# Choosing product-key experts on VectorE: the first eight from a table of 64 sums, and key scores read from PSUM

## The edit

Three things change. The first eight experts come from the 64 sums of the eight largest scores of each half, since none of the eight largest sums can need a score ranked ninth or lower; the ninth to sixteenth scores, all 256 sums and the second eight experts follow. In the first batch the lookup compares with 8 positions instead of 16. ScalarE's copy of the key scores goes: VectorE reads them in PSUM, where they move to the free halves of banks 6 and 7, and TensorE no longer waits for the copy before it spreads x.

```diff
--- before.py
+++ after.py
@@ -124,11 +124,11 @@
         x_wide = sb("x_wide", [P, GROUPS, QUARTER])
         query_sb = sb("query_sb", [P, ROUNDS, 2 * NKEYS])
         query_T = sb("query_T", [P, ROUNDS, 2, P])
-        scores = sb("scores", [P, ROUNDS, 2, NKEYS])
         scores_left = sb("scores_left", [P, 2, NKEYS])
         top1 = sb("top1", [P, 2, TOPK])
         top1_at = sb("top1_at", [P, 2, TOPK], u32)
         pairs = sb("pairs", [P, TOPK * TOPK])
+        first_pairs = sb("first_pairs", [P, EARLY * EARLY])
         pairs_left = sb("pairs_left", [P, TOPK * TOPK])
         best = sb("best", [P, ROUNDS, TOPK])
         pos = sb("pos", [P, TOPK], u32)
@@ -181,7 +181,7 @@
         mix_sum_ps = [bank(2, 0, 1), bank(1, 0, 1)]
         ffn_T_ps, ffn_sum_ps, wide_ps = bank(5, 0, 2, P), bank(6, 0, 1), psum[:, 0:4, 0:QUARTER]
         query_ps, query_T_ps = [bank(4, 0, 2 * NKEYS), bank(5, 0, 2 * NKEYS)], [bank(6, 0, 2, P), bank(7, 0, 2, P)]
-        key_ps = [bank(0, 0, 2, NKEYS), bank(1, 0, 2, NKEYS)]
+        key_ps = [bank(6, 2 * P, 2, NKEYS), bank(7, 2 * P, 2, NKEYS)]
         end_ps, end_sum_ps = bank(2, 0, QUARTER), bank(3, 0, 1)
 
         loaded = [sem(f"loaded{s}") for s in range(RING)]
@@ -210,8 +210,8 @@
             sem, ("mixed", "ffn_gained", "ffn_turned", "ffn_T_ready", "ffn_squared", "ffn_summed", "ffn_rooted",
                   "ffn_rstd_ready"))
         widened, wide_ready = map(sem, ("widened", "wide_ready"))
-        query_copied, query_turned, query_ready, keys_scored, scores_ready = map(
-            sem, ("query_copied", "query_turned", "query_ready", "keys_scored", "scores_ready"))
+        query_copied, query_turned, query_ready, keys_scored = map(
+            sem, ("query_copied", "query_turned", "query_ready", "keys_scored"))
         topk_step, experts_ready, late_ready, peak_ready, gates_ready, dot_ready, gelu_ready, spread_ready = map(
             sem, ("topk_step", "experts_ready", "late_ready", "peak_ready", "gates_ready", "dot_ready", "gelu_ready",
                   "spread_ready"))
@@ -405,8 +405,6 @@
                 act.activation(query_sb[:, r, :], query_ps[r], ACT.Copy, scale=ffn_rstd).then_inc(query_copied, 1)
                 act.wait_ge(query_turned, r + 1)
                 act.activation(query_T[:, r], query_T_ps[r], ACT.Copy).then_inc(query_ready, 1)
-                act.wait_ge(keys_scored, r + 1)
-                act.activation(scores[:, r], key_ps[r], ACT.Copy).then_inc(scores_ready, 1)
 
             def gate_round(r):
 
@@ -548,13 +546,18 @@
                 done.then_inc(topk_step, 1)
                 return taken[0]
 
-            def best_keys(r):
-
-                values = scores[:, r]
+            def first_keys(r):
+
+                values = key_ps[r]
                 first = [step(dve.max(top1[:, h, 0:8], values[:, h, :])) for h in range(2)]
                 for h in range(2):
                     dve.wait_ge(topk_step, first[h])
-                    step(dve.max_index(top1_at[:, h, 0:8], top1[:, h, 0:8], values[:, h, :]))
+                    last = step(dve.max_index(top1_at[:, h, 0:8], top1[:, h, 0:8], values[:, h, :]))
+                dve.wait_ge(topk_step, last)
+
+            def other_keys(r):
+
+                values = key_ps[r]
                 rest = [step(dve.match_replace(scores_left[:, h, :], top1[:, h, 0:8], values[:, h, :], LOWEST))
                         for h in range(2)]
                 second = []
@@ -566,30 +569,38 @@
                     last = step(dve.max_index(top1_at[:, h, 8:16], top1[:, h, 8:16], scores_left[:, h, :]))
                 dve.wait_ge(topk_step, last)
 
-            def best_pairs(r, part, values):
-
+            def add_pairs(target, n):
+
+                link(dve.tensor_tensor(target.rearrange("p (a b) -> p a b", b=n),
+                                       top1[:, 0, 0:n].unsqueeze(2).to_broadcast([P, n, n]),
+                                       top1[:, 1, 0:n].unsqueeze(1).to_broadcast([P, n, n]), ALU.add))
+
+            def best_pairs(r, part, values, n):
+
+                shift = 3 if n == EARLY else 4
                 link(dve.max(best[:, r, part], values))
                 link(dve.max_index(pos[:, part], best[:, r, part], values))
-                dve.tensor_scalar(pos_ab[:, 0, part], pos[:, part], 4, None, ALU.logical_shift_right)
-                link(dve.tensor_scalar(pos_ab[:, 1, part], pos[:, part], TOPK - 1, None, ALU.bitwise_and))
-                link(dve.tensor_tensor(lookup[:, :, part, :], iota[:, :].unsqueeze(1).unsqueeze(1).to_broadcast(
-                    [P, 2, EARLY, TOPK]), pos_ab[:, :, part].unsqueeze(3).to_broadcast([P, 2, EARLY, TOPK]), ALU.is_equal))
-                link(dve.tensor_tensor(lookup[:, :, part, :], lookup[:, :, part, :],
-                                       top1_at[:, :, :].unsqueeze(2).to_broadcast([P, 2, EARLY, TOPK]), ALU.mult))
-                link(dve.reduce_sum(picked[:, :, part], lookup[:, :, part, :], AX.X))
+                dve.tensor_scalar(pos_ab[:, 0, part], pos[:, part], shift, None, ALU.logical_shift_right)
+                link(dve.tensor_scalar(pos_ab[:, 1, part], pos[:, part], n - 1, None, ALU.bitwise_and))
+                found = lookup[:, :, part, 0:n]
+                link(dve.tensor_tensor(found, iota[:, 0:n].unsqueeze(1).unsqueeze(1).to_broadcast(
+                    [P, 2, EARLY, n]), pos_ab[:, :, part].unsqueeze(3).to_broadcast([P, 2, EARLY, n]), ALU.is_equal))
+                link(dve.tensor_tensor(found, found,
+                                       top1_at[:, :, 0:n].unsqueeze(2).to_broadcast([P, 2, EARLY, n]), ALU.mult))
+                link(dve.reduce_sum(picked[:, :, part], found, AX.X))
                 dve.scalar_tensor_tensor(expert[:, r, part], picked[:, 0, part], float(NKEYS), picked[:, 1, part],
                                          ALU.mult, ALU.add).then_inc(experts_ready, 1)
 
             def choose(r):
 
-                dve.wait_ge(scores_ready, r + 1)
-                best_keys(r)
-                link(dve.tensor_tensor(pairs[:, :].rearrange("p (a b) -> p a b", b=TOPK),
-                                       top1[:, 0, :].unsqueeze(2).to_broadcast([P, TOPK, TOPK]),
-                                       top1[:, 1, :].unsqueeze(1).to_broadcast([P, TOPK, TOPK]), ALU.add))
-                best_pairs(r, slice(0, EARLY), pairs[:, :])
+                dve.wait_ge(keys_scored, r + 1)
+                first_keys(r)
+                add_pairs(first_pairs[:, :], EARLY)
+                best_pairs(r, slice(0, EARLY), first_pairs[:, :], EARLY)
+                other_keys(r)
+                add_pairs(pairs[:, :], TOPK)
                 link(dve.match_replace(pairs_left[:, :], best[:, r, 0:EARLY], pairs[:, :], LOWEST))
-                best_pairs(r, slice(EARLY, TOPK), pairs_left[:, :])
+                best_pairs(r, slice(EARLY, TOPK), pairs_left[:, :], TOPK)
                 dve.tensor_scalar(neg_peak[:, r:r + 1], best[:, r, 0:1], -1.0, None, ALU.mult).then_inc(peak_ready, 1)
 
             def share(r):
@@ -831,7 +842,6 @@
             score_keys(0)
             query_units(1, range(KC // 2 + 1))
 
-            pe.wait_ge(scores_ready, 1)
             for c in range(GROUPS):
                 group = slice(c * OWN, (c + 1) * OWN)
                 done = pe.matmul(wide_ps[:, c, :], same[group, :], x_gained[group, :], start=True, stop=True)
```

## The computation

```python
qry = (xc @ w_query).reshape(PEER_CHUNK, PEER_HEADS, PEER_DKEY)
s1 = einsum("chd,hnd->chn", qry[..., :half], sub_keys1)      # 128 scores of each half
s2 = einsum("chd,hnd->chn", qry[..., half:], sub_keys2)
v1, i1 = top_k(s1, 16)
v2, i2 = top_k(s2, 16)
cand = (v1[..., :, None] + v2[..., None, :])                 # 256 sums
top_s, pos = top_k(cand, 16)                                 # 16 experts
eidx = take_along_axis(i1[..., :, None] * 128 + i2[..., None, :], pos)
g = softmax(top_s)
u = expert_down[eidx]; act = gelu(einsum("chkd,cd->chk", u, xc))
vv = expert_up[eidx];  out = einsum("chkd,chk->cd", vv, g * act)
```

## Baseline

| | before |
|---|---|
| time, median of 3 runs | 199.67 us (199.24 to 199.75) |
| the profiled execution's own time | 199.81 us |
| its span, slowest core (all cores) | 198.0 us (193.6 to 198.0) |
| busy share of the span: PE, DVE, ACT, POOL | 51%, 44%, 20%, 26% |
| DMA moved, mean rate | 61.31 MB, 310 GB/s |
| expert gathers; stream and other loads: share of 16 engines' span | 50.6%; 42.3% |
| chain that ended last | DMA 71% (experts 43%, stream 24%, late rows 4%), PE 19% |

### Its profile

One profiled execution on the slowest core, in us unless ns is written; L12 is line 12 of the kernel. 1 busy time (PEld: TensorE's weight loads), 2 busy tenths in 40 slices (PEclk: granted clock), 3 DMA queues, 4 the chain that ended last, 5 costly groups with the idle time before them and its releaser, 6 DMA issues.

```text
span 198.0 us, 2107 instructions; the slowest of 8 cores (193.6 to 198.0 us)
## 1 busy us (share of the span) xinstructions
PE 101.5 (51%) x810; PEld 50.4 (25%) x810; DVE 86.5 (44%) x211; ACT 40.1 (20%) x72; POOL 50.8 (26%) x45
## 2 busy tenths in 40 slices
PE   0099999999883847933036000774223332133062
PEld 0079988733430314201013000121001111001011
DVE  1278461003172100981441898874353453428401
ACT  2476262214211302131004003000000000001301
POOL 1004314000000000060524323253443534527400
PEclk9999999999997585665555555555555555555555
DMA  4999999999999999989999999999999999996850
GB/s 104 312 286 351 343 325 344 340 347 329 275 314 360 324 356 330 322 324 280 301 338 361 324 339 344 354 329 351 344 346 341 348 343 341 324 300 238 233 193 26
DMA packets 13170, 61.31 MB, mean 310 GB/s; under 512 B 1604, under 2 KB 1860, under 8 KB 9576
## 3 DMA queue, kind: packets, MB, share of 16 engines
q0 software_dynamic: 5184, 33.56, 50.6%
q1 hardware_dynamic: 7832, 27.60, 42.3%
q10 hardware_dynamic: 144, 0.01, 0.1%
HBM read 61.04 MB, written 0.13 MB: 309 GB/s over the span
## 4 chain that ended last, share of the span: by engine, by line
DMA 71%; PE 19%; issue 4%; POOL 3%; DVE 1%; POOLq 1%; SPq 0%; ACT 0%; DVEq 0%
DMA ring<-in_experts,expert 43%; DMA ring<-in_stream 24%; PE psum L655 4%; DMA ring<-in_experts,late_rows 4%; PE psum L670 3%; PE psum L710 2%; PE psum L712 2%; PE psum L711 2%; PE psum L680 1%; PE psum L678 1%; PE psum L679 1%; POOL ring L321 1%; POOL ring L316 1%; POOLq L62 1%; PE psum L699 1%
## 5 line engine op out<-in xcount | busy, mean ns | idle before, releaser
L655 PE MATMUL psum<-ring,spread 128*32 128x256 f32 x256 | 31.4, 634 | 69.1 <-DVE spread L615 61.6
L306 POOL DMA_INDIRECT ring<-in_experts,expert x28 | 33.2, 1187 | 100.4 <-DVE expert L580 51.5
L608 DVE SCALAR_TENSOR_TENSOR ring<-ring,x_wide 128x1024 f32<-128x1024 f32 x32 | 38.7, 1223 | 32.9 <-DMA ring<-in_experts,expert 32.9
L655 PEld LDWEIGHTS psum<-ring,spread 128*32 128x32 f32 x256 | 9.2, 156 | 90.7 <-DVE spread L615 73.4
L420 ACT ACTIVATE gelu<-dots,stats 128x2 f32<-128x2 f32 x16 | 4.7, 296 | 75.4 <-DVE ring L608 75.4
L655 PE MATMUL psum<-ring,ffn_T 128*32 128x256 f32 x128 | 14.4, 582 | 6.8 <-DMA ring<-in_stream 6.5
L251 POOL TENSOR_TENSOR lo<-ring,hi 128x1024 fp32r<-128x1024 f32 x3 | 7.2, 2395 | 25.1 <-ACT hi L340 25.1
L670 PE MATMUL psum<-h_T,ring 128*128 128x256 f32 x16 | 5.7, 532 | 10.2 <-DMA ring<-in_stream 10.2
L554 DVE MAX8 top<-scores 128x8 f32<-128x128 f32 x4 | 1.0, 285 | 17.9 <-ACT scores L409 17.9
L340 ACT ACTIVATE hi<-ring 128x1024 fp32r<-128x1024 f32 x7 | 7.4, 1057 | 5.2 <-PE psum L680 3.4
L655 PEld LDWEIGHTS psum<-ring,ffn_T 128*32 128x32 f32 x128 | 4.3, 146 | 15.1 <-DMA ring<-in_stream 13.5
(11 more groups left out here) (155 smaller groups left out, 143.9 us busy)
## 6 DMA issues: line engine op xcount, KB each, us to landing
ring<-in_stream SPq DMA_DIRECT2D x48, 512.0 KB, 18.0
x_T<-in_all_T SPq DMA_DIRECT2D x2, 512.0 KB, 6.9
squares_keys<-in_keys SPq DMA_DIRECT2D x2, 512.0 KB, 18.9
ring<-in_experts,expert POOLq DMA_INDIRECT x28, 11.6
x_own<-in_residual SPq DMA_DIRECT2D x1, 128.0 KB, 17.4
ring<-in_experts,late_rows POOLq DMA_INDIRECT x8, 7.7
out_x<-x_att SPq DMA_DIRECT2D x1, 128.0 KB, 1.7
mask<-in_hidden SPq DMA_DIRECT2D x1, 64.0 KB, 11.5
```

What stands on the lines that cost most here:

```text
L306: pool.indirect_dma_start(ring[:, 2 * home(g):2 * home(g) + 2, :].rearrange("p a d -> p (a d)"), None, experts, bass.IndirectOffsetOnAxis( ...
L608: dve.scalar_tensor_tensor(down_of(g), down_of(g), 1.0, x_wide[:, :, :].rearrange("p c n -> p (c n)"), ALU.mult, ALU.mult, accum_out=dots[ ...
L655: done = pe.matmul(target[c * OWN:(c + 1) * OWN, :], left, rows[:, c * QUARTER:(c + 1) * QUARTER], start=start, stop=stop)
```

## A guess before measuring

The prediction took the DMA engines to bound the kernel; experts some 3 us earlier would fill idle DMA time, gaining 0.6 to 1.2 us, likeliest 0.85, hence 198.8 us, 198.0 to 199.7 in 8 of 10 cases.

## Measured

Run time went down by 0.65%.

The changed kernel took 197.98 us (median of 5 runs, 197.95 to 198.54) against 199.67 us before (199.24 to 199.75, 5 runs). The two medians lie 1.69 us apart. The ratio estimated from the runs, which is used from here on, is 0.9935, with a 95% interval of 0.991 to 0.996: about 1.3 us faster, between 0.8 and 1.8 us. On a kernel of 199.67 us that is 198.4 us.

The account below looks back on a forecast made before the run.

Parts of the forecast that it names:

- What bounds the stretch: Where the change acts, DMA bounds; a shorter choice of experts pays only as far as DMA runs dry before the gathers.
- The 3 us on VectorE: Round 0's choice: copy 0.42 us, second eight 1.5 us, smaller operations about 1.1 us; first experts some 3 us earlier.
- The price set aside for reading PSUM: In VectorE's choice, an extra add and a slower read of PSUM may cost 0.2 us.
- The size of the hole: Idle DMA as the stream runs out: 0.58 us on core 7, 1.98 us on core 1; gain 0.6 to 1.2 us.
- Round 1 and the rest: Round 1's experts come about 15 us before their gathers; only VectorE's relief counts, worth nothing while DMA is full.
- The way to end slower: Earlier gathers delay the last stream units, the second round's scores and the slowest core's landings: about 200.6 us; slower 0.08.

## Review

### Why the prediction was right, and where its size was short

**The main cause.** The change makes the kernel faster because it starts the first expert gather 2.83 us earlier (3.67 us after the key scores instead of 6.50), while the last of the weight stream still flows, and so closes a stretch in which the DMA engines ran dry (the hole). In the mean of the cores 1.28 us of idle DMA from 84 to 96 us became 0.17 us, and the time fell to 0.9935 of what it was, by about 1.3 us. With the whole change in place and only the gathers held until 6.72 us after the scores, 0.22 us later than before, the ratio to the kernel before was 1.000 (0.9978 to 1.0021); held until 9.56 us, 1.0122.

**The time.** The prediction said 198.8 us, 198.0 to 199.7 us in 8 of 10 cases. The ratio gives 198.4 us, inside that range; the median of 197.98 us lies 0.02 us below it. Way and cause came as forecast, the gain was larger than the likeliest one.

**What bounds the stretch: right.** The prediction held that DMA bounds the kernel and that VectorE's choice pays only as far as DMA would otherwise stand idle. A kernel that takes round 0's first eight expert numbers straight from the positions of the best scores of each half (so other rows are gathered) starts its first gather 2.10 us earlier yet, and its ratio stayed at 0.9935 (0.9917 to 0.9954): once the hole is closed, earlier experts brought no gain that could be measured.

**The 3 us on VectorE: right.** It was put together from the copy (0.42 us), the second eight moved behind (1.5 us) and smaller operations (1.1 us), 3 us in all, less 0.2 us for the added work. Measured: 2.83 us. The copy's part was 0.39 us in the kernel before with only the copy and TensorE's wait for it left out. From the add of the sums to the writing of the experts it took 3.10 us before (81.34 to 84.44 us on core 7) and 2.10 us after (80.15 to 82.25 us on core 3), so the smaller operations gave 1.0 us; the rest, 1.4 us, is the second eight. The operations shrank as the sum assumed: 0.42 us for 256 elements became 0.23 for 64 (the add) and 0.29 for 128 (the lookup). The price set aside for reading PSUM wasn't there: VectorE's search over 128 scores took 0.29 us from PSUM and 0.28 us from SBUF, its two first maxima 0.50 and 0.49 us. These are the rows of before (core 7), and then those of after (core 3):

```profile
78.87 0.49 DVE L554 MAX8 top<-scores 128x8 f32<-128x128 f32 x2 [13.19 <-ACT scores L409]
...
79.33 0.28 DVE L557 FIND_INDEX8 top_at<-top,scores 128x8 uint32<-128x128 f32 x1
```

```profile
79.09 0.50 DVE L552 MAX8 top<-psum 128x8 f32<-128x128 f32 x2 [13.38 <-PE psum L818]
...
79.83 0.29 DVE L555 FIND_INDEX8 top_at<-top,psum 128x8 uint32<-128x128 f32 x1
```

The Trainium skill, VectorE: DVE Perf Modes (Why PSUM operands drop a tier), says that a PSUM operand in fp32 is held to the plain rate; these rows fit it if the read from SBUF ran at the plain rate too, as it was no faster.

**The size of the hole: short.** This term was mis-sized. The prediction took the idle time of two stretches of 2 us, 0.58 us on core 7, the slowest of the traced execution, and 1.98 us on core 1, and 0.85 us as likeliest; the gain was about 1.3 us (0.8 to 1.8 us). Two things in how it was read can make it short. First, it leaned on the slowest core of one execution. Which core ends last changes (core 7 in the trace of before, core 3 after, with 198.0 and 196.2 us), and the mean of the eight spans fell from 196.1 to 194.6 us, by 1.5 us; the mean hole, which shrank by 1.11 us, was the better guide. Second, it read idle time from the DMA share alone. These two windows of core 7 before, of 6 us each, show that a full share can stand for a low rate:

```profile
core 7: us, PE busy (x) PEld busy (x) DVE busy (x) ACT busy (x) POOL busy (x), PEclk, DMA share, GB/s
84.00:90.00 6.00, 2.81 (x25) 0.65 (x18) 4.78 (x17) 2.29 (x4) 3.90 (x4) 0.67 0.91 324
90.00:96.00 6.00, 0.97 (x2) 0.25 (x2) 1.23 (x2) 0.00 (x0) 1.40 (x1) 0.50 1.00 276
```

And the same windows of core 7 after:

```profile
84.00:90.00 6.00, 1.28 (x16) 0.31 (x16) 4.92 (x17) 2.71 (x4) 3.01 (x3) 0.93 0.97 334
90.00:96.00 6.00, 2.23 (x10) 0.70 (x10) 1.66 (x3) 0.00 (x0) 1.40 (x1) 0.50 0.99 330
```

The engines counted as fully busy from 90 to 96 us before, but moved 276 GB/s, and 330 after. By bytes, core 7 gained (10 + 54) GB/s times 6 us, 0.38 MB, which is 1.1 us at 340 GB/s. In the mean of the cores, 285 GB/s became 341 from 84 to 96 us: 0.67 MB, or 2.0 us. Not all of that lasts. Read in windows of 2 us, the mean rate was 290 to 311 GB/s from 90 to 102 us before and 301 to 320 GB/s from 96 to 106 us after, at shares of 0.96 to 1.04: much the same spell of low rate, come later. From 102 to 114 us core 7 moved 348 and 332 GB/s in two windows before, 320 and 324 after, 0.22 MB less. In the mean of the cores 0.15 MB was given back from 96 to 114 us, which leaves a lead of 0.52 MB, or 1.5 us at 341 GB/s, near the measured gain. So the bytes agree with the mean hole once the later spell is counted; that the low rate cost the prediction anything beyond its choice of cores is not shown. Why the rate is lower there at a full share was not tried; the spell comes after the first gathers in both kernels.

**Round 1 and the rest: as forecast, with less proof.** The prediction gave round 1's shorter choice, the lighter VectorE and the wait that TensorE lost no gain, since round 1's experts come about 15 us before their gathers. On core 7 they were written 17 us ahead before (115.46 us, the gather at 132.47 us) and 19 us after (110.87 and 130.07 us). All three parts are in the kernel whose gathers were held to 6.72 us, and it came to 1.000 (0.9978 to 1.0021), though its gathers were 0.22 us later than before, which by the cost of the longer hold (2.4 us for 3.06 us) may hide some 0.2 us of gain. With the change in round 0 alone the ratio was 0.9949 (0.9922 to 0.9976), which can't be told from 0.9935; a share of 0.1 or 0.2% for round 1 isn't shut out by that run.

**The way to end slower: its first half happened, not its second.** It was that early gathers share the queues with the last units of the stream, delay them, and delay the end. The units were delayed. This is the last weight unit of the stream at TensorE on core 1, in the kernel before, in the changed one, and in the one that takes the first experts from positions:

```profile
89.19 1.08 PE L655 MATMUL psum<-ring,ffn_T 128*32 128x256 f32 x8 [1.83 <-DMA ring<-in_stream]
```

```profile
92.73 1.08 PE L666 MATMUL psum<-ring,ffn_T 128*32 128x256 f32 x8 [5.06 <-DMA ring<-in_stream]
```

```profile
95.02 1.08 PE L674 MATMUL psum<-ring,ffn_T 128*32 128x256 f32 x8 [7.59 <-DMA ring<-in_stream]
```

TensorE waits 1.83, 5.06 and 7.59 us for it; on the eight cores it is 1.47 to 2.18, 2.79 to 7.93 and 7.08 to 8.83 us. The Trainium skill, DMA: Bandwidth & Descriptors (Queues, rings and completion order), says that each DMA engine takes turns between the queues that have work, packet by packet; by that rule a stream unit queued beside four gathers lands later the earlier they start, and the trace agrees. The delay didn't reach round 1: what the last unit feeds, round 1's scores, stands in TensorE's order behind the first four gathers' sums anyway. VectorE began round 1's choice on core 1 at 108.37 us after and at 110.57 us before, in the mean of the cores at 107.6 and 109.5 us.

### What to carry to other kernels

Where DMA bounds a kernel, a shorter chain on a compute engine was worth the idle DMA time that it closed here, and no more that could be measured: find the hand-over at which one stream of transfers ends and the next hasn't begun, and take what the second needs off its path. Size such a hole over all cores, not on the slowest of one execution. Count the bytes moved as well as the busy share, over a window long enough to see whether a spell of low rate is gone or only comes later. To see whether a forecast gain comes from one release, keep the whole change and hold only that release back to its old place; then read where it started, as a hold can land later than meant.

### What the runs showed of the hardware

- On core 7 of the kernel before, a DMA share of 1.00 stood for 276 GB/s from 90 to 96 us and for 348 GB/s from 102 to 108 us.
- The first gather normally starts 0.28 us after the expert numbers are written. Held by a further semaphore wait, it started 0.89 us after the instruction that released it (88.72 to 89.61 us on core 1, held to the second eight experts; 86.17 to 87.06 us, held to VectorE's first maximum over the 256 sums). The cause was not tried. The second of these holds was meant to start the gather 6.50 us after the scores, and the 0.6 us between the two waits are most of the 0.68 us by which it came late.
- VectorE's FIND_INDEX8 over 128 fp32 scores took 0.29 us from PSUM and 0.28 us from SBUF, two MAX8 together 0.50 and 0.49 us.
